# A four-layer diffusion backbone on eight cores: another order of projection groups, v tiles and norm chunks, and another first buffer of the probability ring

**Profile.** One profiled execution on the slowest core, in us unless ns is written; L12 is line 12 of the kernel. 1 busy time (PEld: TensorE's weight loads), 2 busy tenths in 40 slices (PEclk: granted clock), 3 DMA queues, 4 the chain that ended last, 5 costly groups with the idle time before them and its releaser, 6 DMA issues.

```text
span 2067.9 us, 36342 instructions; the slowest of 8 cores (2056.3 to 2067.9 us)
## 1 busy us (share of the span) xinstructions
PE 1902.6 (92%) x13052; PEld 936.4 (45%) x13052; DVE 961.6 (47%) x1461; ACT 1131.3 (55%) x1660; POOL 311.8 (15%) x423
## 2 busy tenths in 40 slices
PE   2799999999989878999989899999999896799999
PEld 1345665444434334444434466644444343344444
DVE  1685556532243366533257655564312335664311
ACT  2678996532046697531057799953302678963200
POOL 1443111000024300000024311100000350000000
PEclk8899999999999899999999999999999999999999
DMA  9587554385455751385454665536733657324451
GB/s 184 131 176 172 102 101 81 63 145 100 82 102 129 179 202 63 68 145 94 82 102 113 166 134 103 103 59 113 125 70 67 137 158 212 121 42 82 87 111 48
DMA packets 53768, 235.37 MB, mean 114 GB/s; under 512 B 9952, under 2 KB 10080, under 8 KB 31072
## 3 DMA queue, kind: packets, MB, share of 16 engines
q0 software_dynamic: 27824, 160.53, 43.5%
q1 hardware_dynamic: 25776, 72.51, 9.9%
HBM read 350.55 MB, written 37.75 MB: 188 GB/s over the span
## 4 chain that ended last, share of the span: by engine, by line
PE 69%; ACT 13%; issue 6%; DVE 6%; DMA 6%; POOL 0%; DVEq 0%; ACTq 0%; SPq 0%; POOLq 0%
PE ps L900 21%; PE ps L886 21%; PE ps L701 8%; ACT work L985 7%; PE ps L874 5%; PE ps L764 4%; PE ps L708 4%; PE ps L746 2%; DMA slab<-w_qk 2%; DMA nv<-vst 1%; ACT work L1003 1%; DMA nk<-work 1%; DMA slab<-w_ada 1%; PE ps L670 1%; DVE vst L1188 1%
## 5 line engine op out<-in xcount | busy, mean ns | idle before, releaser
L886 PE MATMUL ps<-hT,slab 128*128 128x512 bf16 x2048 | 446.5, 379 | 2.8 <-ACT hT L944 2.8
L900 PE MATMUL ps<-work,slab 128*128 128x512 bf16 x2048 | 443.2, 379 | 0.0
L985 ACT ACTIVATE work<-ps 128x1024 bf16<-128x1024 f32 x320 | 304.7, 1023 | 24.8 <-PE ps L746 23.4
L900 PEld LDWEIGHTS ps<-work,slab 128*128 128x128 bf16 x2048 | 200.4, 98 | 241.6
L886 PEld LDWEIGHTS ps<-hT,slab 128*128 128x128 bf16 x2048 | 199.4, 98 | 242.6 <-issue 4.6
L701 PE MATMUL ps<-hT,slab 128*128 128x512 bf16 x1024 | 255.3, 391 | 35.8 <-ACT hT L944 25.4
L764 PE MATMUL ps<-work 128*128 128x129 bf16 x2560 | 205.6, 223 | 1.0 <-DVE rsn_osb L1143 0.5
L1210 DVE SCALAR_TENSOR_TENSOR xT_sb<-ps,modT,xT_sb 128x512 f32<-128x512 f32 x64 | 48.1, 751 | 303.9 <-PE ps L900 303.9
L933 ACT ACTIVATE sqs<-xT_sb 128x512 bf16<-128x512 f32 x70 | 44.1, 630 | 257.7 <-DVE xT_sb L1210 225.9
L764 PEld LDWEIGHTS ps<-work 128*128 128x128 bf16 x2560 | 148.8, 98 | 74.0 <-issue 66.7
L701 PEld LDWEIGHTS ps<-hT,slab 128*128 128x128 bf16 x1024 | 101.9, 100 | 167.4 <-issue 55.1
(11 more groups left out here) (131 smaller groups left out, 2124.2 us busy)
## 6 DMA issues: line engine op xcount, KB each, us to landing
slab<-w_fc POOLq DMA_DIRECT2D x64, 1024.0 KB, 8.7
slab<-w_ada POOLq DMA_DIRECT2D x48, 1024.0 KB, 9.5
slab<-w_qk POOLq DMA_DIRECT2D x16, 1024.0 KB, 10.6
nk<-work SPq DMA_DIRECT2D x64, 256.0 KB, 3.1
nv<-vst SPq DMA_DIRECT2D x64, 256.0 KB, 3.2
tabs<-bias SPq DMA_DIRECT2D x16, 1024.0 KB, 7.9
hT<-bias SPq DMA_DIRECT2D x16, 1024.0 KB, 6.2
slab<-w_v POOLq DMA_DIRECT2D x8, 1024.0 KB, 9.4
```

Source lines behind the costliest of these rows:

```text
L886: ins = e.matmul(bank(n % 4), slab(it)[:, kc * 512 + (f % 4) * 128:kc * 512 + (f % 4) * 128 + 128], h3[:, kc, half(hf)], start=kc == 0, st ...
L900: ins = e.matmul(bank(g % 4), slab(it)[:, kc * 128:(kc + 1) * 128], h1T[:, kc, half(hf)], start=kc == 0, stop=kc == 31)
L985: e.activation(out=PT[n % 160 % 6], in_=ps[:, 1024 * (n % 2):1024 * (n % 2) + 1024], func=AF.Exp, scale=0.125)._wait_ge(sd_mm, n + 1).then ...
```

**Timings so far.**

- time, median of 3 runs: 2072.01 us (2070.49 to 2073.16)
- span of the profiled execution, slowest core: 2067.9 us (the page lists no other time of its own for it)
- spans of the eight cores: 2056.3 to 2067.9 us
- TensorE (PE) matmul busy: 1902.6 us, 92%
- ScalarE (ACT) busy: 1131.3 us, 55%
- VectorE (DVE) busy: 961.6 us, 47%
- GpSimd (POOL) busy: 311.8 us, 15%
- chain that ended last: PE 69%, ACT 13%, issue 6%, DVE 6%, DMA 6%

**Task.**

```python
for l in range(4):
    h = rms_norm(x, norm_mix_g[l]) * (1 + scale) + shift
    q, k, v = split(h @ w_qkv)                  # 1024 -> 3 x 1024
    q, k = rms_norm(q), rms_norm(k)             # per head of 64
    if l % 2 == 0:                              # differential attention, 8 heads
        q, k = rope_2d(q), rope_2d(k)           # latent tokens only
        p = softmax(q @ k.T / 8)                # two maps a head
        o = rms_norm((p[0] - lam * p[1]) @ v, g_sub) * (1 - lambda_init)
    else:                                       # neighbourhood attention, 16 heads
        p = softmax(window(q @ k.T / 8 + bias) ++ context(q @ k.T / 8))
        o = p @ v
    x = x + gate * (o @ w_o)
    h = rms_norm(x, norm_mlp_g[l]) * (1 + scale2) + shift2
    x = x + gate2 * (relu(h @ w_fc1) ** 2 @ w_fc2)   # 1024 -> 4096 -> 1024
# also returned: k and v of every layer for the context tokens
```

**Patch.**

`late_norm` hands out one norm chunk a group instead of two. In `proj_order` the blocks of slab 0 second half and slab 1 first half change places in all layers (before, in layer 1 alone), the v tiles are dealt out anew, and the differential layers keep four v tiles for the tail, between the last head norms. The last unit's norm, `de` parts 2 and 3, goes one and two groups later among the output projection's groups. The ring PT of the differential layers starts at buffer 4 (kst) instead of 0 (t1), with the waits of the first exponentials to match.

```diff
--- before.py
+++ after.py
@@ -53,7 +53,7 @@
 
     got = {start: sq(l, w, 7, 1), start + 1: [("nsq", l, w, 1, 7), ("nrs", l, w, 1), ("ntw", l, w, 0, 1)]}
     for c in range(8):
-        here = got.setdefault(start + 2 + c // 2, [])
+        here = got.setdefault(start + 2 + c, [])
         here += ([("ntw", l, w, c + 1, 1)] if c < 7 else []) + [("nap", l, w, c, 1)]
     return got
 
@@ -62,11 +62,11 @@
 
     groups, back = [], []
     vs = [("v", l, s, t) for s in range(2) for t in range(8)]
-    nv = [2, 2, 2, 2, 2, 2, 0, 4] if l else [0, 4, 2, 2, 2, 2, 0, 4]
+    nv = [[0, 4, 2, 2, 2, 2, 0], [2, 2, 2, 2, 2, 4, 2, 0], [2, 2, 2, 2, 2, 2, 0], [2, 2, 2, 2, 2, 4, 2, 0]][l]
+    nv += [0] * (8 - len(nv))
     blocks = [[(X, 2 * j + i, hf) for X in (1, 0) for i in range(2)] for j in range(3) for hf in range(2)]
     blocks += [[(X, 6 + i, hf) for hf in range(2) for i in range(2)] for X in (1, 0)]
-    if l == 0:
-        blocks[1], blocks[2] = blocks[2], blocks[1]
+    blocks[1], blocks[2] = blocks[2], blocks[1]
     for b, block in enumerate(blocks):
             here = [vs.pop(0) for _ in range(nv[b])]
             for n, (X, c, hf) in enumerate(block):
@@ -85,8 +85,10 @@
                         groups += [[v] for v in here]
                 elif here and (n >= 1 or len(here) > 3):
                     groups.append([here.pop(0)])
-    tail = [("qn",) + back[-1]]
-    tail += [("qf",) + back[-1]] if is_na(l) else [("qf",) + back[-2], ("qf",) + back[-1]]
+    if is_na(l):
+        tail = [("qn",) + back[-1], ("qf",) + back[-1]]
+    else:
+        tail = [vs.pop(0), ("qn",) + back[-1], ("qf",) + back[-2], vs.pop(0), ("qf",) + back[-1], vs.pop(0), vs.pop(0)]
     if l > 0:
         extra = late_norm(l, 0, 0)
         return [("ones", l)] + spread(groups, extra) + tail
@@ -115,7 +117,7 @@
             out.append(("adh" if kb == 2 else "ada",) + ada[u])
         if kb == 9:
             out.append(("de", l, u, 0))
-    return out, [[("de", l, 15, 1)], [("de", l, 15, 2)], [("de", l, 15, 3)]]
+    return out, [[("de", l, 15, 1)], [], [("de", l, 15, 2)], [], [("de", l, 15, 3)]]
 
 
 def na_order(l):
@@ -761,7 +763,7 @@
                             e.wait_ge(ed_c, 3 * (U - 1) + a // 3 + 1)
                         own = kb < 8 and kb // 2 == (4 * hq + qb) // 2
                         V = V1d if own else Vsd
-                        ins = e.matmul(acc_d(a), PT[n % 160 % 6][:, m * 512 + qb * 128:m * 512 + (qb + 1) * 128],
+                        ins = e.matmul(acc_d(a), PT[(n % 160 + 4) % 6][:, m * 512 + qb * 128:m * 512 + (qb + 1) * 128],
                                        V[:, kb, c, 0:129], start=kb == 0 and a % 3 == 0, stop=kb == 9,
                                        skip_group_check=True)
                     ins.then_inc(av_d, 1)
@@ -973,16 +975,16 @@
                 elif kind == "ds":
                     l, u, kb = it[1:]
                     if n % 160 == 0:
+                        e.wait_ge(k_bf, 16 * (l + 1))
+                    if n % 160 in (0, 1):
+                        e.wait_ge(k_st[n % 160], 16 * 8 * (l + 1))
+                    if n % 160 == 2:
                         e.wait_ge(q_t3, 32 * (l // 2 + 1))
-                    if n % 160 == 2:
+                    if n % 160 == 4:
                         e.wait_ge(q_fin, 32 * (l + 1))
-                    if n % 160 == 4:
-                        e.wait_ge(k_bf, 16 * (l + 1))
-                    if n % 160 in (4, 5):
-                        e.wait_ge(k_st[n % 160 - 4], 16 * 8 * (l + 1))
                     if n >= 6:
                         e.wait_ge(av_d, n - 5)
-                    e.activation(out=PT[n % 160 % 6], in_=ps[:, 1024 * (n % 2):1024 * (n % 2) + 1024], func=AF.Exp,
+                    e.activation(out=PT[(n % 160 + 4) % 6], in_=ps[:, 1024 * (n % 2):1024 * (n % 2) + 1024], func=AF.Exp,
                                  scale=0.125)._wait_ge(sd_mm, n + 1).then_inc(ex_d, 1)
                 elif kind == "de" and it[3] == 2:
                     U = 16 * (it[1] // 2) + it[2]
```

**Forecast.** TensorE bounds the kernel where the change acts, with savings in idle stretches between stages: 24 + 6 + 5 + 3 = 38 us, less 2 for new short waits, from 2072 gives 2036 us, range 2023 to 2055.

**Outcome.** Change in run time: -1.6%.

The changed kernel takes 2038 us where the one before takes 2072.6 us: the ratio is 0.9835, 95% interval [0.9814, 0.9856], or 34 us. Two of the four executions of the changed kernel (2253 and 2318 us) fell in a slower state, in which all cores of one die have a lower granted clock, and are left out of the ratio; the other two took 2037.45 and 2039.16 us. The forecast was 2036 us, range 2023 to 2055 us.

What follows compares the result with a forecast made beforehand.

Steps and rivals of the forecast that it cites:

- the norm of the second token half: Layers 2 to 4 projections: three stalled stretches lose 29 us; six groups put ahead of that half win back 24.
- The neighbourhood attention starts: VectorE's add into vst waits 10.7 us for the last v stores; earlier v tiles end that, gaining 5 us.
- will catch the stream next: Neighbourhood attention: third unit's bias tables, taking 18.3 us to land, become the next wait, so only 5 us is gained.
- The later last norm: Last unit's transpose two groups later covers a 2.0 us wait in each of two layers: 3 of 4.0 us.
- The start of differential attention: First exponentials wait for the last rotary work; key buffers first and four tail v tiles regain 6 of 18.6 us.
- The rival to the forecast: Eight qk groups in a row and v-store waits cause some 10 us clock drops per layer: 2078 us; slower 0.04.

**Why the prediction was right, and where a term was off.**

**The main cause of the gain is the norm of the second token half.** Before the change TensorE reached that half in layers 2 to 4 while VectorE and ScalarE were still applying the norm. It waited 18.4 us in all for hT, the normed activations, and ran the matmuls in between and after at the low clock. The prediction counted 24 us for this, from 29 us lost. With the exchanged blocks and the slower pace of the norm chunks alone the kernel took 2045.8 us, 25 us less than before (ratio 0.9879), and the three projections became 26.7 us shorter. Counting the matmuls that the stalled stretches lacked, rather than their idle time, gave the right size: 29 us against 18.4 us.

**Most of this part hangs on the pace, which the prediction did not separate.** With the blocks exchanged and two norm chunks a group the kernel took 2060.6 us, a gain of 8 us by the ratio and 10 us by the stages: ScalarE fell behind with the head norms, and TensorE waited 14.7 us for its squares. The slower pace without the exchanged blocks was not run, so what it would bring alone is not known.

**The neighbourhood attention starts were under-counted: 5 us predicted, 8 to 10 measured.** The step that failed is that the bias tables, asked for at the same moment and taking 18.3 us to land, "will catch the stream next". With only those layers' v tiles moved the kernel took 2060.0 us, 10 us less, and VectorE's wait for the bias tables was 1.5 us, less than the 2.7 us before. The prediction let the stream move and held the load where it was. In layer 4 the load was asked for 5.8 us earlier and, with no v store beside it, landed in 14.2 us instead of 18.3: 9.9 us earlier, while the add that needs it came 9.3 us earlier.

**The later last norm was mis-sized by half: 3 us predicted, 5.6 us measured** with that part alone (2064.4 us; 6.3 us by the stages). The term took the wait (2.0 us twice) and left out the low clock after it, though the same prediction had counted the clock in its first term.

**The start of differential attention was wrong in sign: a gain of 6 us predicted, a loss of 4 to 8 us measured.** The prediction had the first exponentials wait because they write into buffers of the rotary work, so that key buffers first and four v tiles in the tail would take back a third of the 18.6 us. In the kernel before, that buffer held the first exponential up by only 0.82 us of the 3.58 us that TensorE waited for it in layer 1 (and by 0.32 us in layer 3); most of the wait was ScalarE's own queue, with the last head norm ahead of the exponential. The wait did fall with the change (18.6 to 11.2 us), but a wait of 12.3 us for the v copies came in its place. With the v tiles put back between the last query groups and all else of the change kept, the kernel took 2030.6 us, 8 us better than the change by the ratios (0.9798 against 0.9835, whose intervals overlap slightly) and 4.6 us by the stages of layers 1 and 3. The key buffers first brought nothing that can be seen: in that run the longest wait for an exponential was 3.9 us, 4.4 before.

**What the v tiles in the tail cost has two parts.** First, the load of a weight slab starts as the last query group frees its buffer, just ahead of these v tiles, and their stores share the DMA engines with it. With that load held back the stores landed in 3.0 instead of 4.9 us (medians of four), the waits fell to 5.3 us, and the attention stages of layers 1 and 3 became 3.4 us shorter. Second, the v tiles are missing from between the last eight projection groups. The stretch from these groups to the first attention matmul took 1.8 us more in layer 1 and 1.2 us more in layer 3 than with the v tiles put back, and the load made no difference to that. Why these groups are slower in a row was not tested.

**The rival to the forecast named this loss, with too high a price.** Eight projection groups in a row and four v tiles waiting for their stores were to cost some 10 us in every layer (2078 us; 10 us in each of four layers against a gain of 36 would be 2076). They cost 4 to 8 us in two layers together, and the new places of the v tiles in layers 2 and 4 cost under 1 us each (projections 0.7 to 0.8 us longer with these tiles moved alone).

So the total was hit in part by luck. The three parts measured alone bring 25 + 10 + 6 = 41 us, which agrees with the 42 us of the kernel without v tiles in the tail. Less the 4 to 8 us that the tail costs, this is 33 to 37, and 34 were measured. Predicted were 24 + 6 + 5 + 3 - 2 = 36. The attention starts of the neighbourhood layers and the last norm brought 16 us where 8 were forecast, and this made up for the gain of 6 us that turned out to be a loss.

**What to carry to other kernels.**

Price a stall of TensorE by the matmuls that its stretch did not do, not by its idle time: here 18.4 us of waits cost 26.7 us, and 4.0 us of waits 6.3 us. When the consumer of a busy engine's work is moved back, spread that work as well: moving alone brought 8 to 10 us, moving and spreading 25. Filler ahead of a stage brings its stores along, so ask what else starts on the DMA engines then; and it is missing where it was taken from, here 1.2 to 1.8 us a layer. When a wait ends and all behind it comes earlier, the transfers behind it come earlier too.

**What the runs showed of the hardware.**

- The granted clock fell from 2.4 to 1.2 GHz around idle stretches of very different length: waits of 0.8 to 1.8 us with one matmul after each (a clock of 0.66 over 14 us of layer 2, before the change), a single wait of 2.02 us (0.88 over 14 us at 347 us), a single wait of 3.56 us. After this last one eight 128x512 matmuls took 3.62 us, where eight take 1.89. A wait need not have this effect: in the changed kernel eight matmuls behind a wait of 1.98 us took 1.89 us, at a clock of 1.00. The Trainium skill, "TensorE: Matmul & The Clock Gate", in "Part 1: The HAM clock gate", states that TensorE's clock is gated between these two levels by how busy it has been; the traces here agree, with windows of 0.66 to 0.88 around the waits and 1.00 in the same stretches without them.

```profile
163.08 0.39 PE L721 MATMUL ps<-xs,bonesb_sb 128*128 128x512 bf16 x1 [1.98 <-ACT xs L954]
...
163.80 1.89 PE L703 MATMUL ps<-hT,slab 128*128 128x512 bf16 x8
```

- Two 256 KB stores took 8.1 and 6.2 us while a 1 MB load was on its way, and 2.0 to 3.1 us (four stores) with that load held back, though the store is issued by SyncE and the load by GpSimd. That is what the Trainium skill, "DMA: Bandwidth & Descriptors", says in "Issuing engines are not separate DMA queues": transfers started by different engines run on the same 16 DMA engines and interleave. The single store that the third v copy waited for kept ScalarE idle for 5.70 us.
